# Loading the first map of experts 3 to 29 by 4 MB instead of 2 MB in a mixture-of-experts layer

**Profiler page.** How to read it: one execution, slowest core, us unless ns; L and a number is a source line. 1 busy time by engine, 2 the same in 40 slices (tenths; PEclk the granted TensorE clock), 3 DMA queues, 4 the chain that set the end, 5 groups by cost and what they waited for, 6 DMA issues and landing times.

```text
span 1292.9 us, 14026 instructions
## 1 busy us (share of the span) xinstructions
PE 1257.2 (97%) x5726; PEld 548.7 (42%) x5726; DVE 351.8 (27%) x636; ACT 216.8 (17%) x369; POOL 30.0 (2%) x79
## 2 busy tenths in 40 slices
PE   5999999999999999999999999999999999999995
PEld 3445688888443333333333333333333333333332
DVE  3467787322441111211111211111211111211113
ACT  3166631110220100111000110100111000101001
POOL 1000000100000000000000000000000000000000
PEclk8999999999999999999999999999999999999999
DMA  9732668997398999999999999999999999999994
GB/s 355 260 131 75 203 209 313 371 348 269 124 397 373 428 427 427 429 427 428 427 428 427 428 428 427 416 429 427 427 428 427 428 428 427 426 427 427 428 424 202
DMA packets 75007, 476.03 MB, mean 368 GB/s; under 512 B 7264, under 2 KB 39200, under 8 KB 47680
## 3 DMA queue, kind: packets, MB, share of 16 engines
q1 hardware_dynamic: 68928, 454.23, 85.5%
q0 software_dynamic: 3312, 20.45, 4.2%
q10 hardware_dynamic: 2704, 0.47, 0.2%
HBM read 474.07 MB, written 1.05 MB: 367 GB/s over the span
## 4 chain that ended last, share of the span: by engine, by line
PE 77%; DMA 14%; ACT 4%; DVE 3%; issue 1%; SPq 1%; DVEq 0%; ACTq 0%
PE bank L875 28%; PE bank L890 15%; DMA arena<-in_exp_w 13%; PE bank L736 11%; PE bank L834 4%; PE bank L929 4%; PE bank L657 2%; PE bank L604 2%; PE bank L627 2%; PE bank L843 2%; PE bank L980 1%; PE bank L673 1%; DMA arena<-in_w_mod 1%; ACT arena L1088 1%; ACT arena L1082 1%
## 5 line engine op out<-in xcount | busy, mean ns | idle before, releaser
L875 PE MATMUL bank<-arena,temps 128*64 128x512 f32 x2112 | 463.3, 594 | 8.3 <-DMA arena<-in_exp_w 8.3
L875 PEld LDWEIGHTS bank<-arena,temps 128*64 128x64 f32 x2112 | 147.8, 137 | 320.3 <-issue 299.0
L890 PE MATMUL bank<-arena,temps 128*64 128x512 f32 x1024 | 226.8, 595 | 0.1
L1633 DVE TENSOR_SCALAR temps<-bank 128x512 f32<-128x512 f32 x33 | 22.8, 691 | 665.4 <-PE bank L875 665.4
L890 PEld LDWEIGHTS bank<-arena,temps 128*64 128x64 f32 x1024 | 70.5, 137 | 133.5 <-issue 128.1
L736 PE MATMUL bank<-arena 128*128 128x256 f32 x512 | 111.2, 379 | 0.0
L1195 ACT ACTIVATE temps<-temps 128x512 f32<-128x512 f32 x33 | 20.8, 630 | 506.1 <-DVE temps L1633 506.1
L736 PEld LDWEIGHTS bank<-arena 128*128 128x128 f32 x512 | 97.3, 190 | 14.9 <-issue 1.9
L929 PE MATMUL bank<-temps,hot 64*128 64x512 f32 x256 | 63.6, 615 | 0.0
L834 PE MATMUL bank<-vtokb,hot 128*64 128x512 f32 x256 | 62.0, 605 | 0.0
L673 PE MATMUL bank<-arena 128*128 128x512 f32 x128 | 56.3, 593 | 0.4 <-ACT arena L1083 0.4
(11 more groups left out here) (269 smaller groups left out, 858.1 us busy)
## 6 DMA issues: line engine op xcount, KB each, us to landing
arena<-in_exp_w SPq DMA_DIRECT2D x187, 2048.0 KB, 24.2
arena<-in_w_in SPq DMA_DIRECT2D x20, 1024.0 KB, 6.3
arena<-in_w_mod POOLq DMA_DIRECT2D x16, 1024.0 KB, 7.5
arena<-in_exp_w SPq DMA_DIRECT2D x10, 1024.0 KB, 26.0
arena<-in_w_mod SPq DMA_DIRECT2D x16, 512.0 KB, 11.4
arena<-in_w_pool_proj SPq DMA_DIRECT2D x4, 1024.0 KB, 8.4
arena<-in_w_rnn_proj SPq DMA_DIRECT2D x4, 1024.0 KB, 7.5
arena<-in_w_out SPq DMA_DIRECT2D x4, 1024.0 KB, 10.9
```

Of the source, the lines that this page charges most:

```text
L875: last = mm(psum[4 + q][h * SLOTS:(h + 1) * SLOTS, :], xg[:, k // 4, k % 4, :], w1_at[s][:, r, o:o + HALF], start=False, stop=(k == KT - 1))
L890: last = mm(psum[6][h * SLOTS:(h + 1) * SLOTS, :], actT[:, c, r, :], w2_at[s][:, r, h * HALF:(h + 1) * HALF], start=(c == 0 and r == 0), s ...
```

**Old kernel.**

| | us |
|---|---|
| median of 3 runs (1293.9 to 1295.02) | 1294.78 |
| time of the profiled execution | 1294.77 |
| its span | 1292.9 |
| TensorE busy in the span | 1257.2 |

**Computes.**

```python
def moe(h, w_r, b_r, w1, b1, w2, b2):            # h: 256 x 1024
    logits = (h @ w_r + b_r).astype(jnp.float32)
    top_v, top_i = lax.top_k(logits, TOP_K)      # 4 of 32
    top_w = jax.nn.softmax(top_v, axis=-1)
    comb = ...                                   # 256 x 32 weights
    out = jnp.zeros_like(h)
    for e in range(N_EXPERTS):
        z = h @ w1[e] + b1[e]                    # w1[e]: 1024 x 2048, f32
        glu = jnp.minimum(z[:, :D_FF], SWIGLU_LIMIT)
        lin = jnp.clip(z[:, D_FF:], -SWIGLU_LIMIT, SWIGLU_LIMIT)
        act = glu * jax.nn.sigmoid(SWIGLU_ALPHA * glu) * (lin + 1)
        out = out + comb[:, e:e + 1] * (act @ w2[e] + b2[e])   # w2[e]: 1024 x 1024
    return out
```

**Change tried.** For experts at loads 18 to 179 the first map comes as two loads of 4 MB, 32 KB a partition, each over two adjoining places; one semaphore tells that both have landed, and the load waits until TensorE has done with both. The order of the places is changed so that pairs adjoin, and rows of the input are assigned to partitions by four. Among the first nine loads, the first three of expert 1 now go ahead of the second map of expert 0. Besides, two products whose result nobody reads are put into the head, the products of the second bias (`bias_rows`) go behind the second map of item 0, and near the end two steps of VectorE change places.

```diff
--- before.py
+++ after.py
@@ -32,6 +32,7 @@
 FILL = (3, 1, 2)
 CPI = 6
 FETCHED = 2
+FOUR = 3
 TWICE = 15
 NP = E + 1
 FIXED = NP - 2
@@ -50,7 +51,7 @@
 RING = len(RING_SLOTS)
 MOD_SLOTS = [ACC, ACC + 1, TMP, TMP + 1, M2, ROWS_AT, TMP + 2, TMP + 3]
 OUT_SLOTS = [XC, XC + 1, ACC, ACC + 1]
-PAIRS = [UT, WIN, TMP, TMP + 2, RING_SLOTS[2], RING_SLOTS[0], XC, ACC, M2]
+PAIRS = [UT, WIN, TMP + 2, TMP, ACC, M2, RING_SLOTS[2], RING_SLOTS[0], XC]
 WSLOTS = len(PAIRS)
 RING_CHUNKS = 4 + 2 * HEADS + 4 + 12 + 1 + 8
 GM_SLOTS = [ROWS_AT, M2, XC, XC + 1]
@@ -362,11 +363,32 @@
 
             return load_no(i, c) % WSLOTS
 
+        def by_four(i):
+
+            return isinstance(i, int) and FOUR <= place_of(i) < E - 2
+
+        def is_double(q, c):
+
+            s = (q * CPI + c) % WSLOTS
+            return FOUR <= q < E - 2 and c in (0, 2) and s + 1 < WSLOTS and PAIRS[s + 1] == PAIRS[s] - 2 or (
+                FOUR <= q < E - 2 and c in (0, 2) and s + 1 == WSLOTS and PAIRS[0] == PAIRS[s] - 2)
+
+        signals, counts = [], [0] * WSLOTS
+        for n in range(E * CPI - CPI):
+            if n % CPI and is_double(n // CPI, n % CPI - 1):
+                signals.append(signals[-1])
+            else:
+                counts[n % WSLOTS] += 16
+                signals.append((n % WSLOTS, counts[n % WSLOTS]))
+
         def landed_at(i, c):
 
-            if isinstance(i, int):
-                return 16 * (load_no(i, c) // WSLOTS + 1)
-            return i * 16 + 16 * ((LAST + c) // WSLOTS + 1 - FIXED)
+            s, value = signals[load_no(i, c)]
+            return expert_landed[s], value if isinstance(i, int) else i * 16 + (value - 16 * FIXED)
+
+        def four_rows(e, c):
+
+            return I["exp_w1"][0, ds(e, 1), c // 2 * 512:(c // 2 + 1) * 512, :].rearrange("a (p r) n -> p (a r) n", r=4)
 
         def expert_src(e, c):
 
@@ -397,6 +419,18 @@
             def load_expert(q, e, c):
                 s = (q * CPI + c) % WSLOTS
                 sp.dma_start((w1_at if c < 4 else w2_at)[s], expert_src(e, c)).then_inc(expert_landed[s], 16)
+
+            def load_by_four(q, e, c):
+
+                s = (q * CPI + c) % WSLOTS
+                if c >= 4:
+                    load_expert(q, e, c)
+                elif is_double(q, c):
+                    to = arena[:, (PAIRS[s] - 2) * CW:(PAIRS[s] + 2) * CW].rearrange("p (r n) -> p r n", r=4)
+                    sp.dma_start(to, four_rows(e, c)).then_inc(expert_landed[s], 16)
+                else:
+                    r = 2 * (1 - c % 2)
+                    sp.dma_start(w1_at[s], four_rows(e, c)[:, r:r + 2, :]).then_inc(expert_landed[s], 16)
 
             def load_last(e, c):
 
@@ -460,16 +494,16 @@
             load_expert(0, 0, 3)
             sp.wait_ge(*chunk_used(chunk_no["rp", 1]))
             sp.wait_ge(*chunk_used(chunk_no["rp", 2]))
-            load_expert(0, 0, 4)
+            load_expert(1, 1, 0)
             sp.wait_ge(*chunk_used(chunk_no["rp", 3]))
-            load_expert(0, 0, 5)
+            load_expert(1, 1, 1)
             sp.dma_start(x1, I["x"][0].rearrange("(t p) d -> p t d", p=P)).then_inc(xres_landed, 16)
             sp.wait_ge(wo_done, 2 * TT)
-            load_expert(1, 1, 0)
-            load_expert(1, 1, 1)
+            load_expert(1, 1, 2)
+            load_expert(0, 0, 4)
             sp.wait_ge(ssq3_ready, 2 * TT)
             sp.wait_ge(v_ready, TT)
-            load_expert(1, 1, 2)
+            load_expert(0, 0, 5)
             sp.dma_start(b2s, I["exp_b2"][0]).then_inc(b2_landed, 16)
             for q in range(1, E - 1):
                 if q == FETCHED:
@@ -479,10 +513,13 @@
                     n = q * CPI + c - WSLOTS
                     if n == 0:
                         load_refill(e, c)
-                    if n > 0:
+                    if n > 0 and not (c and is_double(q, c - 1)):
+                        n += int(is_double(q, c))
                         sp.wait_ge(w_used, place_done(n // CPI) * CPI + n % CPI + 1)
                         if q == E - 2:
                             load_last(e, c)
+                        elif q >= FOUR:
+                            load_by_four(q, e, c)
                         else:
                             load_expert(q, e, c)
             last_item = sp.value_load(more[0:1, 0:1], min_val=0, max_val=MORE - 1) + (NP - 1)
@@ -634,6 +671,9 @@
 
                 for k in range(KT):
                     n = 2 * g + k // 4
+                    if g == 0 and k == 6:
+                        pe.wait_ge(consts_ready, 2)
+                        fill(psum[3], 1)
                     pe.wait_ge(mod_landed[4 * g + k // 2], 32)
                     for q in range(2):
                         for w in range(2):
@@ -840,7 +881,8 @@
                 pe.wait_ge(xgt_ready, n + 2)
                 b = psum[4]
                 for j in range(4):
-                    last = nc.tensor.transpose(b[:, j * P:(j + 1) * P], xgt[:, j // 2 * 256 + j % 2:j // 2 * 256 + 256:2], ident[:, :])
+                    src = xgt[:, j:HALF:4] if by_four(n) else xgt[:, j // 2 * 256 + j % 2:j // 2 * 256 + 256:2]
+                    last = nc.tensor.transpose(b[:, j * P:(j + 1) * P], src, ident[:, :])
                 last.then_inc(xT_done, 1)
 
             def arrive_half(i, c):
@@ -850,12 +892,12 @@
                 elif isinstance(i, int) and load_no(i, c) == WSLOTS:
                     pe.wait_ge(half_landed, 16)
                 else:
-                    pe.wait_ge(expert_landed[slot_of(i, c)], landed_at(i, c))
+                    pe.wait_ge(*landed_at(i, c))
 
             def arrive_rest(i, c):
 
                 if (not isinstance(i, int) and c in tail_half) or (isinstance(i, int) and load_no(i, c) == WSLOTS):
-                    pe.wait_ge(expert_landed[slot_of(i, c)], landed_at(i, c))
+                    pe.wait_ge(*landed_at(i, c))
 
             def first_map(i, first=False):
 
@@ -867,12 +909,13 @@
                     arrive_half(i, c)
                     for r in range(2):
                         k = 2 * c + r
+                        kx = 4 * (c // 2) + 2 * (1 - c % 2) + r if by_four(i) else k
                         if r:
                             arrive_rest(i, c)
                         for q in range(2):
                             for h in range(2):
                                 o = q * D + h * HALF
-                                last = mm(psum[4 + q][h * SLOTS:(h + 1) * SLOTS, :], xg[:, k // 4, k % 4, :],
+                                last = mm(psum[4 + q][h * SLOTS:(h + 1) * SLOTS, :], xg[:, kx // 4, kx % 4, :],
                                           w1_at[s][:, r, o:o + HALF], start=False, stop=(k == KT - 1))
                         if first and k == 0:
                             last.then_inc(half_used, 1)
@@ -971,8 +1014,6 @@
                     scatter(i - 1)
                 if not last:
                     gather(i + 1)
-                if first:
-                    bias_rows()
                 pe.wait_ge(act_ready, i + 1)
                 if first:
                     pe.wait_ge(items_ready, 1)
@@ -990,6 +1031,8 @@
                     second_map_halves(i)
                 else:
                     second_map(i)
+                if first:
+                    bias_rows()
 
             first_gather()
             pe.wait_ge(*read_of("vt", 3))
@@ -1689,8 +1732,8 @@
             mout_half(1, 0).then_inc(mout_ready, 1)
             then(mout_half(1, 1))
             dve.wait_ge(mout_ready, TT)
+            variance(1)
             output(0)
-            variance(1)
             output(1)
 
 
```

**Forecast.** The prediction took the weight queue, about 428 GB/s without a gap in the expert stretch, to bound the kernel. Terms -4.4 + 3 + 5.5 - 1.5 = +2.6 us gave 1297 us, range 1288 to 1303 us.

**Effect.** Run time stayed within half a per cent, up by 0.32%.

The changed kernel takes 1299.27 us (median of 8 executions, 1297.37 to 1300.63) beside 1294.51 us for the kernel before: ratio 1.0032, 95% interval 1.0022 to 1.0041, so it is slower by about 4 us (the medians lie 4.8 us apart). The profiled execution has a span of 1297.7 us against 1292.9. (One execution of the kernel before took 4619 us and is left out of the ratio.)

What follows compares the result with a forecast made beforehand.

Steps and rivals of the forecast that it cites:

- The end hangs on the queue: Whole kernel: whatever idles the weight queue or changes its rate moves the end; TensorE's work does so only through slots.
- Gain of rate: Expert loads: a 4 MB load halves a fixed cost per load, 108 chunks times 0.04 us, about -4.4 us.
- Start: From about 385 us: slots free 3.5 us earlier, but the first 4 MB load waits for two slots; +3 us.
- Repeated expert: Item 15, whose weights free nothing: a 4 MB load waits for item 16's slot, four loads bridging instead of five; +5.5 us.
- Head: Clock of 0.50 at 24 to 28 us: products nobody reads may give back 1.5 us.
- its other side: Larger pieces lift the queue to 435 GB/s or more, about -9 us, repeat costs half: 1289 us; faster had chance 0.36.

**Why the prediction was right, and where a step of it was off.**

The main cause: a load of 4 MB may start only when the second of its two places is free, which leaves the weight queue one place less to run ahead, and where TensorE leaves the places full the queue stands still. The end of the kernel follows that queue. With 2 MB loads that merely waited that late the kernel took 1300.9 us, with neither the late wait nor the 4 MB 1290.9 us; the changed kernel takes 1299.3 us, the kernel before 1294.5 us. The forecast was 1297 us and slower, by this mechanism.

The DMA view gives the bytes moved from the start of the span to any moment, and with them the terms one by one. The last column turns the MB that the changed kernel lacks into us, at 0.428 MB a us; with a minus its queue is ahead.

| until, us | before, MB | changed, MB | queue behind, us |
|---|---|---|---|
| 385 | 97.51 | 98.09 | -1.4 |
| 450 | 123.51 | 123.07 | +1.0 |
| 793 | 270.16 | 270.44 | -0.7 |
| 840 | 289.83 | 286.92 | +6.8 |
| 1200 | 443.79 | 441.65 | +5.0 |

- *The end hangs on the queue.* Held. The queue of the changed kernel is 5.0 us behind at 1200 us, and its last busy stretch ends about 5 us later (busy share 0.68 over 1270 to 1275 us before, 0.69 over 1275 to 1280 us after). That TensorE must wait for both halves of a pair and has two chunks to do after it (7.09 us instead of 3.65 us) did not set the end: with the last pairs of loads split to 2 MB the kernel still took 1299.0 us, now waiting for the last weights.
- *Gain of rate, 4.4 us forecast.* Nearly held: between the gaps the queue makes good 1.7 us (450 to 793 us) and 1.8 us (840 to 1200 us), 0.5% of the bytes. The working behind it, a fixed cost of a load that a double load halves, is not shown by that, and its best slice was misread (the rows have 437 GB/s, not 435). The Trainium skill, DMA: Bandwidth & Descriptors, section Bandwidth, shows the rate still rising from 341 GB/s for a transfer of 1 MB to 425 GB/s for one of 16 MB, with transfers issued from GpSimd. The trace agrees in direction only: here the loads stand in a queue of SyncE, and 2 MB ones already move 427 GB/s.
- *Start, +3 us forecast.* Nearly held: from 385 to 450 us the queue loses 2.4 us. The old gap at 385 to 400 us shrinks (share 0.77 before, 0.92 after), and a new one stands at 410 to 420 us, until the first 4 MB load goes out at 416.9 us.
- *Repeated expert, +5.5 us forecast.* This is the term that was mis-sized: from 793 to 840 us the queue loses 7.5 us. The wait was as forecast, 24.4 us from a landing at 792.3 us to the issue of the next 4 MB load at 816.7 us. Too small was what I set aside for running dry and starting again, 0.8 us where about 2.7 were lost: the queue thins out from 808 us on (share 0.69, 0.30 and 0.22 in three slices of 1 us), moves nothing from 811 us, and moves bytes again from 817 us. The two chunks after a joint landing, which the forecast named, are probably a part of the gap: with 2 MB loads that waited as late it was 4.4 us instead of 8.0. Nor does the loss belong to that one load. With it split the time did not move (1299.2 us): 3.8 us of the gap stayed, and 3.7 us moved to 830 to 840 us, in front of the next 4 MB load. It belongs to every such load as long as the places are full. With the eleven loads split that stand at the start and behind the repeat, and 43 left at 4 MB, the kernel took 1291.2 us.
- *Head, -1.5 us forecast.* Held: the first product of the first map stands at 362.13 us instead of 363.60, with the granted clock at 24 to 28 us at full speed, 2.4 GHz, instead of 0.50, the 1.2 GHz level. Before, TensorE was busy for only 1.85 of the 4 us ahead of that stretch, and 3.45 us after the change. The 24 products there start 1.5 us later than before and take 10.54 us instead of 13.47.

Summed from the table: -1.4 in the head, +2.4 at the start, +7.5 at the repeat and -3.5 for the rate give +5.0 us; the ratio says +2.8 to +5.3. The forecast of +2.6 was short mostly by the 2 us at the repeat. Its direction was less sure than it reads now: it gave slower 0.43 and faster 0.36, and its other side, a rate at which the queue gains 9 us, comes to 1290 us by its own terms, not 1289.

**What to carry to other kernels.**

When a transfer is made larger in a ring of buffers, count two things apart: what the rate gains where the queue is already full (here 0.5%), and how much later the larger transfer may start. The second costs only where the consumer leaves the buffers full, so keep small transfers there and large ones, if at all, where the queue is behind. Here even that mixture (0.9974 of the time before) was not measurably faster than small transfers throughout (0.9978). A gap in a queue that is closed at one transfer may only move to the next one: look behind the gap before its length is called a gain.

**What the runs showed of the hardware.**

TensorE's granted clock fell in places that I had not expected, while TensorE had work. In the kernel with 2 MB loads and the late wait it was 0.77 over 385 to 400 us, with TensorE busy for all 15 us of it; the kernel before has 1.00 in the expert stretch. In the changed kernel it was 0.82 at 1275 to 1280 us, after waits of 1.1 and 0.6 us for VectorE that the kernel before has as well, at full clock; from 1278.5 to 1281.5 us it was 0.50, the 1.2 GHz level. The last second map took 8.81 us there, its two parts 2.81 and 4.54 us in the kernel before. What brings such a dip in one execution and not in another was not tried. Executions of the changed kernel spread over 3.3 us, the seven of the kernel before that count over 1.1 us. The three with a mean granted clock of 0.998 took 1297.4 to 1297.8 us, the five at 0.995 to 0.997 took 1298.8 to 1300.6 us, so the dips may be a part of the 4 us; but the fastest, 1297.37 us, is still slower than the slowest of those seven, 1295.02 us.
